# The second attention of a two-layer transformer: q kept token-major through norm, bias and rotation, k, v and residual turned inside the q projection, scores by row halves, values in four groups

## The diff under test

k, v and the residual are turned while the q projection runs (behind its units 2 and 6). The q row stays token-major: one pass takes it from PSUM with rstd and bias, the rotation acts on 16 of each head's 64 columns, and four turns with two copies bring it to feature-major. A new input of 128 x 544 holds the bias and the tables in that form. The two kv heads share one key tile and use 64 rows of the array each, where each had a tile of 128 rows half filled with zeros. Probabilities are scaled and turned in four groups of two items, and the value products write 64 rows of the result for each kv head. The output projection waits for each half of its input by itself. The residual's bias is added by GpSimd.

```diff
@@ -71,7 +71,8 @@
 OWN_PAIRS = NF // 2
 HALF_D = D // 2
 K_ORDER = (0, 1, 4, 5, 2, 3, 6, 7)
-K_JOB, V_JOB, H_JOB, Q_JOB, ROT_JOB = range(5)
+H_JOB, K_JOB, V_JOB = range(3)
+ROPE_P = 16
 STATS_AT = {False: (2, 4), True: (1, KD - 1)}
 SPREAD_AT = {False: (2, KD - 1), True: (3, 2)}
@@ -274,7 +275,7 @@
     tiles = [Tile("rope_p", "sk", 0, [(w["skv"][0, :, :], KD * P)], near=True, bias=0),
              Tile("value", "sv", 0, [(w["skv"][1, :, :], KD * P)], near=True, bias=1),
              Tile("row", "sq", 0, [(w["sq"][k, :, :], D) for k in range(KD)])]
-    add("swa", tiles, near=True, norm=4, stats=stats(), jobs=[job() for _ in range(5)])
+    add("swa", tiles, near=True, norm=4, stats=stats(), jobs=[job() for _ in range(3)])
     k_tile, v_tile, q_tile = tiles
...
@@ -396,9 +397,9 @@
         act_own = place("act_own", [P, NF, OWN], F32, c)
         c = [at_act]
         q_pre = place("q_pre", [P, KD, OWN], F32, c)
-        q_turned = place("q_turned", [P, KD, OWN], F32, c)
+        q_cos, q_sin = (place(n, [P, KD, ROPE_P], F32, c) for n in ("q_cos", "q_sin"))
         sq_t = place("sq_t", [P, KD, OWN], F32, c)
-        sk = [place(f"sk{i}", [P, NEAR], F32, c) for i in range(2)]
+        sk = [place("sk", [P, NEAR], F32, c)]
         sv = place("sv", [P, 2, P], F32, c)
         row_raw = place("row_raw", [P, HALF_D], F32, c)
         h_tok = place("h_tok", [P, HALF_D], F32, c)
@@ -435,6 +436,10 @@
         rbc_low = dict(ckv=place("rbc_kv", [P, T], F32), cq=place("rbc_q", [P, NEAR], F32))
         c = [at_lambdas]
         lambdas = place("lambdas", [P, 256], F32, c)
+        c = [at_lambdas]
+        q_in_tok = place("q_in_tok", [P, HALF_D + 2 * ROPE_P], F32, c)
+        assert c[0] <= cursor[0]
+        c = [at_lambdas + 1024]
         lam_prod = place("lam_prod", [P, 64], F32, c)
         lam = place("lam", [P, 8], F32)
         gain_sub = place("gain_sub", [P, 1], F32)
...
@@ -562,6 +575,11 @@
                     sp.wait_ge(used, swa.tiles[0].done_at - 1)
                     sp.dma_start(rows_in_tok[:, :, :], own_rows).then_inc(own_rows_in, 16)
+                if un["slot"] == RAW_A and un["before"] is None:
+
+                    sp.wait_ge(o_lo, DH)
+                    sp.wait_ge(m_lo, MH)
+                    sp.dma_start(q_in_tok[:, :], q_rows).then_inc(q_rows_in, 16)
                 if un["before"] is not None:
                     if units[un["before"]]["whole"]:
...
@@ -644,6 +662,10 @@
                     for i, r in enumerate(rows_in):
                         mm = pe.matmul(aux_ps[a % 2][0:width, 0, j:j + 1], r[:, t0:t0 + width], ones[:, 0:1],
                                        start=i == 0, stop=i == len(rows_in) - 1)
+                if own_too:
+                    for half in range(2):
+                        mm = pe.matmul(aux_ps[a % 2][64 * half:64 * half + OWN, 0, 2:3], rows_in[0][:, OWN0:NEAR],
+                                       ones[:, 0:1], start=True, stop=True)
                 mm.then_inc(aux_full, 1)
             def spread(a, r, n):
...
@@ -965,43 +987,56 @@
                             mm.then_inc(used, 1)
                 stats(st, [square_sum])
                 pe.wait_ge(own_ready, KD)
-                moving_rows(q_tile, xg_own, between={1: lambda: stats_spread(st)})
-                auxiliary(dict(what="rotate", a=st.jobs[K_JOB], of=k_tile))
-                auxiliary(dict(what="turn", a=st.jobs[V_JOB], of=v_tile))
-                tokens_first(st.jobs[H_JOB])
-                turn_rows(row_raw, st.jobs[Q_JOB], {0: (tile_out, q_tile.o + 1)})
-
+
+                def keys_and_values():
+                    auxiliary(dict(what="rotate", a=st.jobs[K_JOB], of=k_tile))
+                    auxiliary(dict(what="turn", a=st.jobs[V_JOB], of=v_tile))
+
+                moving_rows(q_tile, xg_own, between={1: lambda: stats_spread(st),
+                                                     2: lambda: tokens_first(st.jobs[H_JOB]), 6: keys_and_values})
+
+                pe.wait_ge(tile_out, q_tile.o + 1)
                 for kv in range(2):
                     for bank in range(2):
                         pe.matmul(tiles_ps[kv][:, bank, 0:2 * NEAR], ident_bf, m_swa[:, :], start=True, stop=True)
+                a = st.jobs[V_JOB] + 1
+                pe.wait_ge(aux_out, a - 1)
                 pe.wait_ge(q_placed, 1)
-                pe.wait_ge(aux_out, st.jobs[ROT_JOB] - 1)
-                pe.matmul(aux_ps[st.jobs[ROT_JOB] % 2][:, 0, :], rot_p, q_pre[:, :, :].rearrange("p d n -> p (d n)"),
-                          start=True, stop=True).then_inc(aux_full, 1)
-
-                pe.wait_ge(q_placed, 2)
-                pe.wait_ge(aux_out, st.jobs[ROT_JOB] + 1)
-                for kv in range(2):
-                    for bank in range(2):
-                        cols = tiles_ps[kv][:, bank, 0:2 * NEAR]
-                        for i in range(2):
-                            jj = 2 * bank + i
-                            mm = pe.matmul(cols[:, i * NEAR:(i + 1) * NEAR],
-                                           sq_t[:, 2 * jj:2 * jj + 2, :].rearrange("p d n -> p (d n)"), sk[kv][:, :],
-                                           start=False, stop=True, skip_group_check=True)
+                for c in range(4):
+                    mm = pe.transpose(aux_ps[a % 2][:, c // 2, c % 2 * P:(c % 2 + 1) * P], row_raw[:, c * P:(c + 1) * P],
+                                      ident)
+                    if c % 2:
+                        mm.then_inc(s_q_turned, 1)
+
+                pe.wait_ge(q_placed, 3)
+                pe.wait_ge(aux_out, a)
+                for bank in range(2):
+                    for i in range(2):
+                        jj = 2 * bank + i
+                        for kv in range(2):
+                            part = slice(64 * kv, 64 * kv + 64)
+                            mm = pe.matmul(tiles_ps[kv][:, bank, i * NEAR:(i + 1) * NEAR],
+                                           sq_t[part, 2 * jj:2 * jj + 2, :].rearrange("p d n -> p (d n)"),
+                                           sk[0][part, :], start=False, stop=True, skip_group_check=True)
                     mm.then_inc(s_scored, 1)
                 for kv in range(2):
-                    pe.wait_ge(s_probs, kv + 1)
+                    for g in range(2):
+                        pe.wait_ge(*((s_probs, 2 * kv + g + 1) if kv + g < 2 else (s_last_probs, 1)))
+                        for kb, (k0, n) in enumerate(SWA_KEYS):
+                            for i in range(2):
+                                mm = pe.transpose(aux_ps[kv][0:n, g, (2 * kb + i) * P:(2 * kb + i + 1) * P],
+                                                  e_swa[:, 4 * kv + 2 * g + i, k0:k0 + n], ident)
+                        mm.then_inc(s_turned, 1)
+                for g in range(2):
+
+                    pe.wait_ge(s_pt, g + 2)
+                    pe.wait_ge(s_pt_more, 1)
                     for kb, (k0, n) in enumerate(SWA_KEYS):
-                        for i in range(4):
-                            mm = pe.transpose(aux_ps[kb][0:n, kv, i * P:(i + 1) * P],
-                                              e_swa[:, 4 * kv + i, k0:k0 + n], ident)
-                    mm.then_inc(s_turned, 1)
-                for kv in range(2):
-                    pe.wait_ge(s_pt, kv + 1)
-                    for kb, (k0, n) in enumerate(SWA_KEYS):
-                        mm = pe.matmul(tiles_ps[kv][:, 0, :], sv[0:n, kb, :],
-                                       pt_swa[0:n, kb, kv * 512:(kv + 1) * 512], start=kb == 0, stop=kb == 1)
+                        for kv in range(2):
+                            part = slice(64 * kv, 64 * kv + 64)
+                            mm = pe.matmul(tiles_ps[g][part, 1, 0:2 * P], sv[0:n, kb, part],
+                                           pt_swa[0:n, kb, kv * 512 + g * 2 * P:kv * 512 + (g + 1) * 2 * P],
+                                           start=kb == 0, stop=kb == 1)
                     mm.then_inc(s_valued, 1)
             def turn_pair(t):
@@ -1044,8 +1079,7 @@
                     window_attention(st)
                 elif st.kind == "row_out":
                     if st.src == "o":
-                        pe.wait_ge(s_out, 2)
-                        moving_rows(st.tiles[0], o_own)
+                        moving_rows(st.tiles[0], o_own, lambda k: ((s_out, 1), (s_out_more, 1))[k // 4])
                         turn_rows(h_tok, st.jobs[0], {0: (row_ready, 1), 2: (row_ready, 2)})
                     else:
                         moving_rows(st.tiles[0], act_own, lambda k: (aux_out, own_pairs.tiles[k // 2].jobs[0]["a"] + 1),
...
@@ -1257,7 +1284,24 @@
                 act.activation(q_pre[:, :, :].rearrange("p (c h) n -> p h c n", h=2),
                                h[:, :, OWN0:NEAR].rearrange("p (h c) n -> p h c n", h=2), ACT.Copy
                                ).then_inc(h_staged, 1)
-                take_row(st.tiles[2])
+                k_tile, v_tile, q_tile = st.tiles
```

(160 more changed lines are left out.)

## What the kernel has to compute

```python
def rms_norm(x, g, eps=EPS):
    y = x * lax.rsqrt(jnp.mean(x * x, axis=-1, keepdims=True) + eps)
    return y * g
def partial_rope(x, cos, sin):
    r = x.shape[-1] // ROT_FRAC_DIV          # 16 of a head's 64 columns
    return jnp.concatenate([apply_rope(x[..., :r], cos, sin), x[..., r:]], axis=-1)
def swa_sink_attention(q, k, v, sinks, k_valid):
    # keys: 16 meta tokens and a window of 128 tokens back
...
        s = jnp.einsum('bqhgd,bkhd->bhgqk', qb, keys) * scale
        s = jnp.where(mask, s, NEG_INF)
        m = jnp.maximum(jnp.max(s, axis=-1, keepdims=True), sink)
        e = jnp.exp(s - m)
        p = e / (jnp.sum(e, axis=-1, keepdims=True) + jnp.exp(sink - m))
        return jnp.einsum('bhgqk,bkhe->bqhge', p, vals)
...
def swa_mixer(h, w_qkv, b_qkv, sinks, w_out, b_out, cos_p, sin_p, k_valid):
    q, k, v = jnp.split(h @ w_qkv + b_qkv, [1024, 1152], axis=-1)   # 16 heads, 2 kv heads, 64 columns each
    q = partial_rope(q.reshape(B, L, 16, 64), cos_p, sin_p)
    k = partial_rope(k.reshape(B, L, 2, 64), cos_p, sin_p)
    o = swa_sink_attention(q, k, v, sinks, k_valid).reshape(B, L, 1024)
    return o @ w_out + b_out
for l in range(2):      # all in float32, width 1024, feed-forward width 2816
    h = h + 0.5 * swiglu(rms_norm(h, ffn1_norm[l]), ...)
    h = h + (ab_mixer if l == 0 else swa_mixer)(rms_norm(h, mix_norm[l]), ...)
    h = h + 0.5 * swiglu(rms_norm(h, ffn2_norm[l]), ...)
out = rms_norm(h, final_norm)
```

## Baseline

| what | before |
|---|---|
| time, median of 3 runs | 1048.75 us (1048.68 to 1048.9) |
| profiled execution | 1047.47 us, span of its slowest core 1045.6 us |
| PE busy | 1006.0 us (96%) |
| DVE, ACT, POOL busy | 606.7, 417.8, 151.0 us |
| end of the q projection, on TensorE | about 943.1 us |
| first q scores | 950.45 us |
| output projection | 966.15 to 973.24 us |
| gate and up products of own tokens | from 975.09 us |

### Its profile

One profiled execution on the slowest core, in us unless ns is written; L12 is line 12 of the kernel. 1 busy time (PEld: TensorE's weight loads), 2 busy tenths in 40 slices (PEclk: granted clock), 3 DMA queues, 4 the chain that ended last, 5 costly groups with the idle time before them and its releaser, 6 DMA issues.

```text
span 1045.6 us, 17829 instructions; the slowest of 8 cores (1041.4 to 1045.6 us)
## 1 busy us (share of the span) xinstructions
PE 1006.0 (96%) x7336; PEld 936.6 (90%) x7336; DVE 606.7 (58%) x917; ACT 417.8 (40%) x729; POOL 151.0 (14%) x159
## 2 busy tenths in 40 slices
PE   5999999999999999999889999999999999997997
PEld 5999999999999999999767799999999999984552
DVE  5544442344444556565765589879789879874000
ACT  5332322132222223222354566556666556653110
POOL 0000000000000222100001135214325314320000
PEclk9999999999999999999999999999999999998999
DMA  9723233323232323201601289777677667878996
GB/s 278 243 82 102 81 84 99 102 81 102 82 101 83 101 81 84 68 27 28 189 1 41 70 280 341 259 217 225 203 220 224 220 204 241 275 217 271 313 317 225
DMA packets 54561, 168.90 MB, mean 162 GB/s; under 512 B 5456, under 2 KB 15184, under 8 KB 54352
## 3 DMA queue, kind: packets, MB, share of 16 engines
q1 hardware_dynamic: 54480, 167.76, 51.5%
HBM read 167.47 MB, written 0.26 MB: 160 GB/s over the span
## 4 chain that ended last, share of the span: by engine, by line
PE 84%; issue 8%; DVE 6%; DMA 1%; ACT 1%; POOL 0%; SPq 0%; POOLq 0%; DVEq 0%; ACTq 0%
PE tile L627 44%; PE tile L635 21%; PE tile L637 10%; DVE w_lo L1349 2%; PE aux L848 2%; PE tile L907 1%; DVE xg_near L1359 1%; PE tile L816 1%; DMA h<-x_t 1%; PE aux L645 1%; PE aux L836 1%; PE aux L655 1%; DVE neg_max L1588 1%; DVE h L1478 0%; PE aux L761 0%
## 5 line engine op out<-in xcount | busy, mean ns | idle before, releaser
L627 PE MATMUL tile<-xg,w_hi 128*128 128x264 f32 x1760 | 288.8, 286 | 12.0 <-DVE xg L1359 11.4
L1082 ACT ACTIVATE w_hi<-raw 128x1024 fp32r<-128x1024 f32 (+1 forms) x167 | 166.6, 1002 | 316.8 <-PE tile L627 302.4
L627 PEld LDWEIGHTS tile<-xg,w_hi 128*128 128x128 f32 x1760 | 245.1, 190 | 12.5 <-issue 12.1
L1349 DVE TENSOR_TENSOR w_lo<-raw,w_hi 128x1024 fp32r<-128x1024 f32 (+1 forms) x167 | 199.5, 1196 | 34.3 <-ACT w_hi L1082 31.2
L635 PE MATMUL tile<-xg_near,w_hi 128*128 128x416 f32 x720 | 217.4, 367 | 1.3 <-DVE xg_near L1359 1.3
L637 PE MATMUL tile<-xg_near,w_lo 128*128 128x208 f32 x720 | 186.0, 258 | 0.0
L627 PE MATMUL tile<-xg,w_lo 128*128 128x264 f32 x880 | 177.7, 284 | 0.0
L635 PEld LDWEIGHTS tile<-xg_near,w_hi 128*128 128x128 f32 x720 | 134.9, 187 | 2.9 <-DVE xg_near L1359 2.1
L637 PEld LDWEIGHTS tile<-xg_near,w_lo 128*128 128x128 f32 x720 | 137.2, 191 | 0.0
L627 PEld LDWEIGHTS tile<-xg,w_lo 128*128 128x128 f32 x880 | 136.3, 189 | 0.0
L627 PE MATMUL tile<-act_all,w_hi 128*128 128x264 f32 x704 | 113.8, 283 | 0.0
(11 more groups left out here) (264 smaller groups left out, 1105.3 us busy)
## 6 DMA issues: line engine op xcount, KB each, us to landing
raw<-w_gu SPq DMA_DIRECT2D x99, 512.0 KB, 4.4
raw_more<-w_gu SPq DMA_DIRECT2D x62, 512.0 KB, 7.2
raw<-w_dn SPq DMA_DIRECT2D x45, 512.0 KB, 4.2
raw_more<-w_dn SPq DMA_DIRECT2D x32, 512.0 KB, 5.4
raw<-w_ab SPq DMA_DIRECT2D x17, 512.0 KB, 3.5
raw_late<-w_gu SPq DMA_DIRECT2D x10, 512.0 KB, 10.4
raw<-w_abo SPq DMA_DIRECT2D x8, 512.0 KB, 5.7
raw_more<-w_swo SPq DMA_DIRECT2D x8, 512.0 KB, 4.7
```

The source lines that it names most:

```text
L627: mm = pe.matmul(pair[:, bank, 0:HALF_T], wt, x[:, part, bank * HALF_T:(bank + 1) * HALF_T], start=start and n == 0, stop=stop and n == 2)
L1082: act.activation(hi, raw, ACT.Copy).then_inc(hi_ready, 1)
L1349: dve.tensor_tensor(lo, raw, hi, ALU.subtract).then_inc(lo_ready, 1)
```

## Timing with the edit

About level: a run takes 0.23% less time than it did.

The kernel after takes 1046.29 us against 1048.72 us for the kernel before, medians of 10 runs each, 2.4 us less; the ratio is 0.9977, 95% interval 0.9969 to 0.9986. The prediction's 1043.7 us was 2.6 us too low, and 1046.29 lies just above the top of its range. The profiled execution took 1046.89 us, and its slowest core, core 1, spans 1045.1 us. The slowest core of the profile before was core 0.

A forecast was written before the change was run, and what follows sets the result against it. It took a serial chain in the second attention, then a DMA-full weight stream, as the bound. Terms summed to 7.6 us off the path, 5 us of it reaching the end: 1043.7 us, range 1041.2 to 1046.2.

The forecast's parts named there:

- The shortened path: From the second attention's q projection to its output projection: the terms together take 7.6 us off TensorE's serial chain.
- Turns inside the q projection and the narrow rotation: Ahead of the scores: k, v and residual turned during the projection, 16 of 64 elements rotated; scores start 2.7 us earlier.
- Scores by row halves: In the attention scores: overlapping pairs take about half of 3.08 us and the first maxima start earlier, 0.6 us.
- Scaling and turning in pairs: Ahead of the value products: multiplying and turning probabilities by twos instead of fours shortens the steps by about 1.5 us.
- Value products by column halves: In the value products, 4.63 us at granted clock 0.69: the same output in pairs takes half, 2.3 us saved.
- an output projection that starts on half of its input: At the attention's end: the output projection starts on the first four chunks, 0.5 us more saved.
- The part that reaches the end: At the kernel's end: the DMA-bound weight stream lets only 5 us of the 7.6 us through.
- the hole: In the weight stream, while two buffers wait for the attention's end: 1330 KB missing against 336 GB/s, 4.0 us to gain.
- slack at the last weights: At the end of the weight stream: a little spare time, taken to lift the 4.0 us gain to 5 us.
- The way to slower: In the last 19 us of products: TensorE, awaiting late weights, loses its clock; some 8 us longer, 1051.5 us; slower 0.04.

## Afterwards

### Why the prediction missed: right mechanism, the stream's gain priced too high

**Main cause.** The change shortened the attention by 6.3 us on the mean of the cores, but the weights behind it are bound by the DMA stream, and the kernel ends only 2.4 us earlier (1046.29 instead of 1048.72 us). TensorE loses the rest to late down weights: the stretch up to the last down product, 16.7 us when no weight is late, takes 24.3 us on the slowest core where it took 17.7, and 4.4 us more than before on the mean of the eight. With half of the down weights left out in both kernels the change gives 5.8 us (1047.22 to 1041.38 us) instead of 2.4. With the two loads behind the attention held back by 6.5 us, and the path left short (the gate and up products start 34.0 us behind the start of the q projection instead of 33.7), the kernel took 1049.76 us, 3.5 us more than the kernel after. So the gain is what the stream got ahead, because the attention's buffers came free earlier, and not the shorter chain as such.

**The shortened path, forecast 7.6 us.** Measured 6.3 us on the mean of the cores, counted from the start of the q projection, and by its terms:

- Turns inside the q projection and the narrow rotation, forecast 2.7 us: 2.4 us (first score 15.0 us behind the start of the q projection before, 12.7 after, the same on every core). The forecast times 944.7 and 947.8 us were met to 0.2 us (944.70 and 947.66 us), in part by luck, as that core began its q projection 0.4 us earlier.
- Scores by row halves, forecast 0.6 us: on the two slowest cores their span fell from 3.08 to 1.68 us, and the time from the first score to the first exponential from 3.30 to 2.75 us, 0.55 us. The Trainium skill, TensorEngine Tiling (Array Packing), section When to Use Tiling, names row tiling by two for a contraction of 64; the trace agrees, with 1.68 against 3.08 us. On the mean of the cores the time to the first exponential fell by 0.9 us.
- Scaling and turning in pairs, forecast 1.5 us: nothing. From the first exponential to the first value product it took 6.98 us before (953.75 to 960.73) and 6.93 us after (950.41 to 957.34). In both kernels TensorE turns all probabilities ahead of the first value product. The last head's turns start 5.2 us behind the first exponential before (958.97) and 4.9 after (955.29), and they run up to the first product, 1.8 and 2.0 us, at a granted clock of 0.50. So the pairs brought 0.3 us, and the turns took it back.
- Value products by column halves, and an output projection that starts on half of its input, forecast 2.3 and 0.5 us: from the first value product to the output projection 5.42 us before and 1.79 us after on the two slowest cores, 3.6 us, and 3.0 us on the mean of the cores. The products also met a higher clock on the slowest core (see the last section). The 0.69 that the prediction gives for the products before is the mean over 957.2 to 966.1 us, with the turns in it; over the products alone, 960.73 to 965.4 us, it was 0.78.

The sum was 1.3 us too high, above all by the 1.5 us of the pairs. That isn't where the forecast of the time failed, as most of the path never reached the end.

**The part that reaches the end, forecast 5 us.** That the DMA stream would take back a part was right, and so was the hole as the thing that can be gained. The step that failed is its size: the prediction took the missing GB/s of two stretches against 336 GB/s, 4.0 us, and added about 1 us of slack at the last weights. Both were too much. The rate falls for other reasons too while the engines are fully busy: the kernel after, with a share of 0.98, moved 306 and 329 GB/s in those two stretches, and 274 GB/s from 1000 to 1020 us at 0.93. What can be filled is idle time, and that is read from the share. As means of the eight cores the share was 0.73 from 957 to 966 us and 0.89 from 966 to 972 before, and 0.97 and 1.00 after: 9 x 0.24 + 6 x 0.11 = 2.8 us. And there was hardly any slack: the kernel before already loses 1.6 us to its late weights (interval 0.2 to 2.3 us), as the run with half of the down weights shows (1047.22 us against 1048.84), and its slowest core needed 17.7 us for the stretch that takes 16.7 undisturbed. Without that 1 us, and with 2.8 us for the hole, the forecast would have been about 1046 us.

The 2.8 us is an estimate worked out afterwards, and not all of it is seen in the profiled pair: there the stream ends 1.2 us earlier, as the kernel after moved fewer GB/s at the same share in other stretches (294 instead of 306 from 943 to 957 us, 298 instead of 310 from 1000 to 1020). Whether that belongs to the change or to these two executions stays open.

**The way to slower**, a fall of TensorE's clock while it waits for weights, priced at 8 us: in the kernel after it did not come. From 1020 to 1036 us TensorE is busy for 11.19 of 16 us, in many short waits of 1.1 us at most, and the granted clock stays at 1.00; the longest wait on any core was 1.3 us. It is real, though. In the run with the two loads held back one core waited 2.14 us for a weight, and from 1034 to 1038 us its clock was 0.63 and 0.52; its last 20 product records took 6.26 us. (The prediction's sum is 0.2 us off here: 8 us more than 1043.7 is 1051.7 and not 1051.5.)

### What to carry to other kernels

Behind a latency-bound stage that precedes a stream of weights, ask two questions: how much earlier TensorE arrives, and how much earlier the last byte can. The second is found from the idle DMA time that the change closes, read from the share of busy time and not from GB/s against the best stretch, and the gain is the smaller of the two plus the slack that is really there; here 6.3 us of path met 2.8 us of idle DMA time, and 2.4 us came out. A second case of the same kernel agrees: holding two loads back made 3.4 us of idle DMA time, and the kernel 3.5 us longer. A few tenths of a microsecond of listed waits for a DMA on the slowest core meant here that no slack was left (0.3 us listed, 1.0 us lost), and then an earlier free buffer is worth more than a shorter chain. The loss is read more safely from the length of the whole stretch, against a core or a run in which no weight is late, than from the list of waits.

### What the runs showed of the hardware

**The rate at a full DMA share isn't constant.** In the kernel after, windows of core 1 with a share of 0.98 to 1.00 moved 306 to 333 GB/s (306 from 957 to 966 us, 333 from 1020 to 1036), and the mean of the eight cores was 294 GB/s from 943 to 957 us, at a mean share of 0.98, against 329 from 978 to 1000 us, at 1.00. The slow stretches are those in which units go to buffers made of short rows, inside the residual's and the tables' storage; that these are the reason was not tried. The Trainium skill, DMA: Bandwidth & Descriptors, section Bandwidth, puts a core's share of its HBM at about 358 GB/s when both cores of a pair stream. The long stretches here stay under it, at 337 GB/s at most, while single windows of 2 us go above it (367 GB/s from 967 to 969 us, kernel after, core 1); the measured rates decide here.

**Half of the partitions is not half of the time.** With only 64 of the 128 partitions of each down unit loaded, 204 to 209 GB/s were moved from 1000 to 1020 us, at a share of 1.07, where whole units moved 298 to 310 GB/s at a share of 0.98 to 0.99 (means of the eight cores).

**The clock decides the value products.** TensorE, nearly idle while VectorE and ScalarE work on the softmax (busy for 0.53 us of the 4 us from 953 to 957 us, kernel before, core 0), is granted 0.50 (1.2 GHz) about when it becomes busy again. Before, on core 0, it stayed there through the turns and half of the value products (0.50 from 957 to 961 us, 0.55 from 961 to 963), and these took 4.63 us. In the kernel after the 16 records of the value products took 1.95 and 1.97 us on cores 0 and 1, but 3.68 us on core 3, where the low clock lasted longer. The windows of the kernel after, core 3:

```profile
955.00:957.00 2.00, 2.00 (x10) 1.20 (x11) 0.14 (x1) 0.45 (x2) 0.00 (x0) 0.50 0.98 281
957.00:959.00 2.00, 2.00 (x12) 1.16 (x10) 0.28 (x1) 0.38 (x1) 0.00 (x0) 0.59 0.99 326
```

And on core 1, where the clock rose before the products began:

```profile
955.00:957.00 2.00, 1.72 (x9) 1.46 (x8) 0.79 (x3) 1.02 (x4) 0.00 (x0) 0.50 0.90 224
957.00:959.00 2.00, 1.92 (x18) 1.19 (x17) 0.62 (x2) 0.65 (x2) 0.00 (x0) 0.90 0.94 266
```

The clock's moment is worth 1.7 us of the path. In this execution no cost of it is seen at the end: core 3 had the shortest span, 1038.8 us, and cores 3 and 7, both with 3.68 us, end 106.3 and 106.6 us behind the start of their q projection, where the mean of the eight is 107.6.
